# ScalarE makes 21 more taps of a depthwise convolution, and one row of u moves out of a weight slot

**Trace summary.** One profiled execution on the slowest core, in us unless ns is written; L12 is line 12 of the kernel. 1 busy time (PEld: TensorE's weight loads), 2 busy tenths in 40 slices (PEclk: granted clock), 3 DMA queues, 4 the chain that ended last, 5 costly groups with the idle time before them and its releaser, 6 DMA issues.

```text
span 729.7 us, 12346 instructions; the slowest of 8 cores (721.0 to 729.7 us)
## 1 busy us (share of the span) xinstructions
PE 678.8 (93%) x4407; PEld 607.4 (83%) x4407; DVE 463.5 (64%) x724; ACT 355.8 (49%) x652; POOL 56.1 (8%) x92
## 2 busy tenths in 40 slices
PE   0789999999999989979999999999999799899996
PEld 0344678998898979979999999999999798788885
DVE  2544789868998798526433444322219997788885
ACT  4535755865566487114302111370036837577762
POOL 0000000011111100100011111100000000022000
PEclk9999999999999999989999999999999999999999
DMA  8996102267756666699899999999996607799980
GB/s 228 302 336 186 35 2 65 66 147 169 164 162 162 192 203 201 185 308 318 295 322 340 321 335 336 341 323 337 339 329 234 229 30 222 255 334 344 344 318 29
DMA packets 34794, 171.26 MB, mean 235 GB/s; under 512 B 3728, under 2 KB 7984, under 8 KB 21168
## 3 DMA queue, kind: packets, MB, share of 16 engines
q1 hardware_dynamic: 22736, 126.30, 54.4%
q0 software_dynamic: 11520, 41.95, 18.7%
q10 hardware_dynamic: 480, 2.24, 1.2%
HBM read 169.93 MB, written 0.54 MB: 234 GB/s over the span
## 4 chain that ended last, share of the span: by engine, by line
PE 59%; DVE 15%; issue 10%; DMA 10%; ACT 4%; SPq 1%; DVEq 0%; ACTq 0%; POOLq 0%
PE PS L831 9%; PE PS L818 9%; PE PS L851 6%; PE PS L864 6%; DMA ring<-units 6%; PE PS L793 5%; DMA adar<-ada 4%; PE PS L741 4%; DVE arena L1484 4%; PE PS L724 4%; PE PS L593 3%; PE PS L577 2%; PE PS L912 2%; DVE adar L1330 2%; DVE xw L1510 2%
## 5 line engine op out<-in xcount | busy, mean ns | idle before, releaser
L1330 DVE SCALAR_TENSOR_TENSOR adar<-adar,csil 128x1024 f32<-128x1024 f32 x66 | 80.3, 1219 | 27.7 <-DMA adar<-ada 27.6
L503 POOL DMA_DIRECT2D adar<-ada x66 | 35.0, 530 | 523.3 <-DVE adar L1330 454.9
L1484 DVE SCALAR_TENSOR_TENSOR arena<-arena,few_s 128x1152 f32<-128x1152 f32 (+1 forms) x88 | 69.2, 849 | 2.3 <-ACT arena L1026 1.7
L608 PE MATMUL PS<-u_low,ring_parts 128*128 128x450 f32 x192 | 70.3, 366 | 0.0
L1663 DVE SCALAR_TENSOR_TENSOR sm<-PS,mod,sm 128x158 f32<-128x158 f32 (+1 forms) x32 | 11.0, 364 | 74.2 <-PE PS L831 45.4
L1214 ACT ACTIVATE wd<-sm 128x158 f32<-128x158 f32 (+1 forms) x32 | 9.6, 320 | 93.9 <-DVE sm L1663 93.9
L831 PE MATMUL PS<-big,ring 128*128 128x158 f32 x384 | 52.3, 297 | 0.0
L1774 DVE TENSOR_TENSOR w_lo<-ring,w_hi 128x2048 fp32r<-128x2048 f32 x20 | 45.8, 2292 | 9.6 <-ACT w_hi L1229 9.5
L831 PEld LDWEIGHTS PS<-big,ring 128*128 128x128 f32 x384 | 51.9, 189 | 0.0
L1229 ACT ACTIVATE w_hi<-ring 128x2048 fp32r<-128x2048 f32 x20 | 38.4, 1920 | 11.4 <-PE PS L864 6.4
L741 PE MATMUL PS<-arena,ring 128*128 128x158 f32 x256 | 37.7, 311 | 3.8 <-DMA ring<-units 3.8
(11 more groups left out here) (305 smaller groups left out, 1576.6 us busy)
## 6 DMA issues: line engine op xcount, KB each, us to landing
ring<-units SPq DMA_DIRECT2D x77, 1024.0 KB, 11.0
adar<-ada POOLq DMA_DIRECT2D x66, 512.0 KB, 7.1
big<-units SPq DMA_DIRECT2D x28, 1024.0 KB, 10.6
prod<-ada POOLq DMA_DIRECT2D x14, 512.0 KB, 16.8
big<-xT SPq DMA_DIRECT2D x8, 675.0 KB, 13.1
ring<-units SPq DMA_DIRECT2D x8, 512.0 KB, 4.8
abc<-acsD SPq DMA_DIRECT2D x8, 316.0 KB, 7.1
prod<-wb SPq DMA_DIRECT2D x2, 512.0 KB, 27.8
```

The source lines that it names most:

```text
L503: pool.dma_start(dst, ada[n]).then_inc(full, 16)
L608: pe.matmul(PS[:, b, 0:SEG], w_high[:, k, :], low, start=False, stop=False)
L1330: dve.scalar_tensor_tensor(out=w, in0=w, scalar=1.0, in1=csil[:, :], op0=ALU.mult, op1=ALU.mult, accum_out=mod[:, t:t + 1]).then_inc(S["ad ...
L1484: ins = dve.scalar_tensor_tensor(out=dst, in0=src, scalar=w, in1=dst, op0=ALU.mult, op1=ALU.add)
```

**Old kernel.**

| what | value |
|---|---|
| median of 3 runs | 727.96 us |
| the profiled execution: its time, its span | 731.63 us, 729.7 us |
| PE busy | 678.8 us (93%) |
| DVE busy | 463.5 us (64%) |
| ACT busy | 355.8 us (49%) |
| DMA, mean over the span | 235 GB/s |

**Task.**

```python
def hybrid_mixer(u, ...):                       # layer 0
    z, xbc, dt_raw, uv = jnp.split(u @ w_in, [o1, o2, o3], axis=-1)
    ...                                         # SSD scan of xbc in both directions -> y
    y = y * jax.nn.silu(z)
    gate_u, v = jnp.split(jax.nn.gelu(uv), 2, axis=-1)
    v = layernorm(v, sg_ln_g, sg_ln_b)
    ...
    return jnp.concatenate([y_ssd, y_sg], axis=-1) @ w_out

def conformer_conv(u, w_pw1, b_pw1, w_dw, b_dw, ln_g, ln_b, w_pw2, b_pw2):   # layer 1
    a = u @ w_pw1 + b_pw1
    a = a[..., :CONF_WIDTH] * jax.nn.sigmoid(a[..., CONF_WIDTH:])
    a = dwconv_centred(a, w_dw, b_dw)           # 31 taps, one filter per channel
    a = jax.nn.silu(layernorm(a, ln_g, ln_b))
    return a @ w_pw2 + b_pw2
```

**Change tried.** The row of the own-window third moves from the ring into a small buffer of its own, so both upper slots come free as soon as the last x group of the first third in order has ended, and every v, z, gu and out unit takes the slots in the order 1, 0, 2, 3. In the convolution, ScalarE makes the first 10 taps of tile 0, the first tap of tile 2 and the first 10 taps of tile 4 as well, and adds the bias in tap 0 of every tile; VectorE's products of tiles 0, 2 and 4 shrink to 21, 30 and 21 taps, and the last addition of the tree has no bias. VectorE adds up tile 1 ahead of gate value 5 instead of behind it.

```diff
@@ -170,8 +170,8 @@
     UNIT_END[UNIT_NO["w2_0", _j]] = UNIT_END[UNIT_NO["w2_0", _j + 1]]
 
 FREE_U = UNIT_NO["out", 0]
-EARLY_SLOTS = [j % RING0 for j in range(KT)] + [0] + [1, 0] * (KT // 2) + [1, 0, 2, 1] + [0, 2, 3, 1] + [0, 2, 3, 1]
-LATE_SLOTS = [0, 2, 3, 1, 4, 5]
+EARLY_SLOTS = [j % RING0 for j in range(KT)] + [0] + [1, 0] * (KT // 2) + [1, 0, 2, 3] + [1, 0, 2, 3] + [1, 0, 2, 3]
+LATE_SLOTS = [1, 0, 2, 3, 4, 5]
 assert len(EARLY_SLOTS) == FREE_U
 SLOT, LOADS = [], []
 _had = {}
@@ -185,10 +185,10 @@
     PREV.append(_of.get(_s))
     _of[_s] = _u
 
-LEFT_BY = {UNIT_NO["v", 2]: ("X", KT - 1, 0), UNIT_NO["z", 2]: ("v", 3, 2)}
-
-
-ROWS_IN = ([("arena", k) for k in range(3)] + [("adar", k) for k in range(2)] + [("zt", 0), ("ring", KT), ("prod", KT)],
+LEFT_BY = {UNIT_NO["v", 2]: ("X", KT - 1, 1), UNIT_NO["v", 3]: ("X", KT - 1, 1)}
+
+
+ROWS_IN = ([("arena", k) for k in range(3)] + [("adar", k) for k in range(2)] + [("zt", 0), ("own", 0), ("prod", KT)],
            [("ring", k) for k in range(KT)], [("prod", k) for k in range(KT)])
 ROW_RUNS = (((6, 7), (7, 8), (3, 5), (5, 6), (0, 3)), ((0, KT),), ((0, KT),))
 HIGH_AT = (7, 1, 2)
@@ -223,7 +223,7 @@
 
 DIAG_TILES, DIAG_BANKS = (6, 7), (7, 4)
 ADDED = (0, 2, 1, 4, 3, 5)
-BY_ACT = (1, 3, 5)
+TAPS_BY_ACT = {0: 10, 1: CW, 2: 1, 3: CW, 4: 10, 5: CW}
 TAPS_IN = {0: 0, 2: 0, 4: 0, 1: 1, 3: 2, 5: 1}
 SUMMED = (0, 2, 1, 4, 3, 6, 5, 7)
 
@@ -280,6 +280,7 @@
 
 
     ring = sb("ring", [P, RING0, UNIT])
+    row_of_own = sb("row_of_own", [P, SEG])
     adar = sb("adar", [P, ADA_OWN, D])
     big = sb("big", [P, KT * COLS])
     u = big[:, :].rearrange("p (k c) -> p k c", c=COLS)
@@ -377,7 +378,7 @@
 
     u_low = part("u_low", [P, KT, COLS], "big")
     ring_parts = part("ring_parts", [P, RING0, UNIT], "ring")
-    rows = {"ring": part("ring_rows", [P, KT + 1, SEG], "ring", 2 * UNIT), "prod": part("prod_rows", [P, KT + 1, SEG], "prod"),
+    rows = {"ring": part("ring_rows", [P, KT, SEG], "ring", 2 * UNIT), "own": part("own_row", [P, 1, SEG], "row_of_own"), "prod": part("prod_rows", [P, KT + 1, SEG], "prod"),
             "arena": part("arena_rows", [P, 3, SEG], "arena"), "adar": part("adar_rows", [P, 2, SEG], "adar", 2 * D),
             "zt": part("zt_rows", [P, 1, SEG], "zt")}
 
@@ -1267,28 +1268,34 @@
             def products(t, t0, t1):
 
                 act.wait_ge(read_by["dve"], READ["pa", t][1])
-                if TAPS_IN[t] == TAPS_IN[1] and t > 1:
-                    act.wait_ge(S["c_ready"], ADDED.index(1) + 1)
+                if t > 1:
+                    act.wait_ge(S["c_ready"], ADDED.index({2: 0, 3: 0, 4: 2, 5: 1}[t]) + 1)
                 for tap in range(t0, t1):
-                    ins = act.activation(taps[TAPS_IN[t]][:, tap, :], ap[:, t, tap:tap + P], ACT.Identity, scale=col("w_dw", tap * KT + t))
-                if t1 == CW:
+                    bias = col("b_dw", t) if tap == 0 else 0.0
+                    ins = act.activation(taps[TAPS_IN[t]][:, tap, :], ap[:, t, tap:tap + P], ACT.Identity, scale=col("w_dw", tap * KT + t), bias=bias)
+                if t1 == TAPS_BY_ACT[t]:
                     ins.then_inc(S["tile_by_act"], 1)
 
             sigmoid(0)
+            products(0, 0, 10)
             sigmoid(1)
-            products(1, 0, 8)
+            products(1, 0, 13)
             sigmoid(2)
-            products(1, 8, 19)
+            products(1, 13, 27)
             sigmoid(3)
-            products(1, 19, CW)
+            products(2, 0, 1)
+            products(1, 27, CW)
+            products(3, 0, 8)
             sigmoid(4)
-            products(3, 0, 10)
+            products(3, 8, 22)
             sigmoid(5)
-            products(3, 10, 21)
+            products(3, 22, CW)
+            products(4, 0, 7)
             sigmoid(6)
-            products(3, 21, CW)
+            products(4, 7, 10)
+            products(5, 0, 5)
             sigmoid(7)
-            products(5, 0, CW)
+            products(5, 5, CW)
             for i, t in enumerate(DIAG_TILES):
                 act.wait_ge(S["last_done"], i + 1)
                 act.activation(cT[:, t, :], PS[:, DIAG_BANKS[i], 0:P], ACT.Identity, bias=col("b_dw", t)).then_inc(S["last_ready"], 1)
@@ -1712,24 +1719,27 @@
             def products(t):
 
                 dve.wait_ge(read_by["dve"], READ["pa", t][1])
-                src = ap[:, t, 0:P]
-                windows = bass.AP(src.tensor, src.offset, [list(src.ap[0]), [1, CW], [1, P]])
-                first = PAR["w_dw"] + t
-                weights_ = par[:, first:first + (CW - 1) * KT + 1:KT].unsqueeze(2).to_broadcast([P, CW, P])
-                steps.mark(dve.tensor_tensor(taps[TAPS_IN[t]][:, :, :], windows, weights_, ALU.mult))
+                t0 = TAPS_BY_ACT[t]
+                src = ap[:, t, t0:t0 + P]
+                windows = bass.AP(src.tensor, src.offset, [list(src.ap[0]), [1, CW - t0], [1, P]])
+                first = PAR["w_dw"] + t0 * KT + t
+                weights_ = par[:, first:first + (CW - 1 - t0) * KT + 1:KT].unsqueeze(2).to_broadcast([P, CW - t0, P])
+                steps.mark(dve.tensor_tensor(taps[TAPS_IN[t]][:, t0:, :], windows, weights_, ALU.mult))
+
+
+            ACT_ENDS = (0, 2, 1, 3, 4, 5)
 
             def add_taps(t):
 
-                if t in BY_ACT:
-                    dve.wait_ge(S["tile_by_act"], BY_ACT.index(t) + 1)
+                dve.wait_ge(S["tile_by_act"], ACT_ENDS.index(t) + 1)
+                steps.settle()
                 p = taps[TAPS_IN[t]]
-                steps.settle()
                 steps.mark(dve.tensor_tensor(p[:, 0:15, :], p[:, 0:15, :], p[:, 16:31, :], ALU.add))
                 for n in (8, 4, 2):
                     steps.settle()
                     steps.mark(dve.tensor_tensor(p[:, 0:n, :], p[:, 0:n, :], p[:, n:2 * n, :], ALU.add))
                 steps.settle()
-                dve.scalar_tensor_tensor(out=cT[:, t, :], in0=p[:, 0, :], scalar=col("b_dw", t), in1=p[:, 1, :], op0=ALU.add, op1=ALU.add).then_inc(S["c_ready"], 1)
+                dve.tensor_tensor(cT[:, t, :], p[:, 0, :], p[:, 1, :], ALU.add).then_inc(S["c_ready"], 1)
 
             dve.wait_ge(S["ada_used"], N_ADA - N_ADA0 - MODS_END)
             gate_values(0)
@@ -1741,8 +1751,8 @@
             gate_values(3)
             add_taps(2)
             gate_values(4)
+            add_taps(1)
             gate_values(5)
-            add_taps(1)
             products(4)
             gate_values(6)
             add_taps(4)

```

**After the run.** Faster: a run takes 0.98% less time than it did.

In the first measurement the changed kernel takes 0.9902 of the time of before (interval 0.9877 to 0.9926): 720.79 and 721.79 us against 727.69 to 729.33. So the gain is 5 to 7 us.

The account below looks back on a forecast made before the run. The prediction took TensorE to set the end in both places, the gating projections and the convolution. Gains of 5.4 and 1.4 us summed to 6.8 us, so 721.2 us, between 718.8 and 724.6.

Parts of the forecast that it names:

- TensorE waits 3.8 us for the third gating unit (the third z unit), and its clock falls: Gating projections: the unit, fetched only after the last value group, takes 12.05 us; TensorE waits 3.8 us, clock 0.50.
- Of 6.7 us lost in the gating projections 1.3 stay as shorter waits, so the slots gain 5.4 us: Gating projections: earlier fetches recover 5.4 of about 6.7 us; full DMA engines leave 1.3 us of waits.
- Half of the 2.9 us that VectorE saves on taps lies ahead of gate value 6, which comes 1.5 us sooner, and the convolution gains 1.4 us: Depthwise convolution: VectorE loses 21 taps, 2.9 us; gate value 6 ends near 579.1 instead of 580.6, gain 1.4 us.
- TensorE waits 3.8 us before the diagonal matmuls: Depthwise convolution: TensorE waits 3.8 us on gate value 6 before the diagonal matmuls, in the kernel before the change.
- ScalarE takes the 21 taps (6.2 us) without ending later: Depthwise convolution: 21 taps at 0.295 us, 10 fitting where ScalarE idles before the second sigmoid; end near 586.5 as now.
- Everything later is paced by TensorE and shifts along: Stages behind the gating and convolution: TensorE sets their pace, so the summed gain of 6.8 us reaches the end.

**Why the prediction was right in its total and wrong in its parts.**

The main cause of the measured gain is VectorE's shorter work ahead of gate value 6 in the convolution: TensorE's diagonal matmuls begin 2.3 us sooner after the input projection, and the clock drop behind their wait is gone, which gives 0.9 us more. With the convolution's part alone the kernel took 723.25 us, 0.9945 of before (4.0 us less); with the slots' part alone 726.16 us, 0.9982 (1.3 us less, within its interval of nothing). With both it took 0.9902 in one measurement and 0.9926 in another, 5 to 7 us less, so the slots brought 1.3 to 3.1 us and the convolution 4.0. The forecast, 721.2 us, lies there, but it had 5.4 us for the slots and 1.4 us for the convolution. Its two errors cancelled, which was luck.

- TensorE waits 3.8 us for the third gating unit (the third z unit), and its clock falls: right. The wait and the low clock behind it vanish as soon as that unit no longer needs the slot with the row of u. Only three of the eight cores had it as one wait of 3.5 to 4.0 us, though; the other five waited in two or more pieces. Over the eight cores the gating stretch falls from 48.2 us (47.3 in another profile with the old slots) to 43.7 to 44.7.
- Of 6.7 us lost in the gating projections 1.3 stay as shorter waits, so the slots gain 5.4 us: this step failed. The forecast looked for the remaining wait at the first gu unit, which came in time. It left out of its sum that the same queue is given the 632 KB load of h (the window of the input x) between the second and the third gu unit. The third one then takes 15 to 19 us from request to landing where TensorE needs it after some 15 (12.93 us of matmuls and 2.15 us of sums), and TensorE waits 0.3 to 4.4 us, depending on the core. This late unit was there before the change on five of the eight cores (15.5 to 20.0 us to land), but not on the three, among them the one whose trace the forecast read, that had waited once and long (3.5 to 4.0 us) for the third z unit. The time is that of the slowest core: over all runs the mean core gained 2.5 us by the slots alone, the slowest 1.4. With h asked for two units later, and nothing else changed, no core waited for a gating unit in the full change (0.9892 of before, against 0.9902 and 0.9926: 0.7 to 2.5 us, not clear of the noise), and the slots alone came to 0.9919 instead of 0.9982: 4.6 us (2.3 to 6.9) from the place of one load. DMA: Bandwidth & Descriptors of the Trainium skill, section on queues, rings and completion order, says that each DMA engine takes one queue's descriptors in ring order and goes round between the queues by packets; the runs agree with the first half as far as they go, as the wait went when the order in the one queue was changed (11.9 us instead of 18.23 for the unit on core 5); the second half no run here shows.
- Half of the 2.9 us that VectorE saves on taps lies ahead of gate value 6, which comes 1.5 us sooner, and the convolution gains 1.4 us: failed, too small. All three shortened products lie ahead of it. The stretch from the input projection (its second channel tile) to the first diagonal matmul fell by 2.3 to 2.4 us on every core (34.1 to 31.7 or 31.8). In the profile tile 4's product took 2.95 us for 21 taps against 4.29 for 31, 1.34 us; only tile 0's saving partly hid behind the second sigmoid, since gate value 1 came 0.65 us sooner. The final additions without bias took 0.29 us each against 0.35. The last sum of the convolution followed: from the input projection to the next projection the stage shrank by 3.3 us (58.4 to 55.1). With 9 taps each of tiles 0 and 4 back on VectorE the stretch was 33.5 us and the kernel took 0.9969 of before, so these 18 taps make 2.4 of the 3.3 us.
- TensorE waits 3.8 us before the diagonal matmuls: true, but the forecast gave no price to the clock behind it. After that wait the granted clock was 0.74 and 0.63 in the first 5 us on core 4, and the 62 diagonal matmuls took 15.7 us on six cores and 16.8 on two; after the change TensorE waits 1.4 us, the clock stays at 1.00, and they take 14.1 (571.49 to 585.57 us). What this saves can't all be cashed, since VectorE's last sum then ends last (TensorE waits 0.65 us for it); the part behind gate value 6 fell by 0.9 us, from 24.3 to 23.4. TensorE: Matmul & The Clock Gate of the Trainium skill, part 1, names 1.2 and 2.4 GHz as the two levels; the trace agrees, with 0.50 at the lowest (behind the wait in the gating of the kernel before) and 1.00 in the windows without a fall; a value between them, such as 0.63, then reads as the mean of a window with both.
- ScalarE takes the 21 taps (6.2 us) without ending later: right. Its busy time rose by 6.5 us (355.8 to 362.3) and no product of its own was late on the path: its last product ended at 579.0 us and VectorE began to add that tile up at 582.2.
- Everything later is paced by TensorE and shifts along: right on the mean of the cores. The 187.0 us between the gating and the convolution are the same with every variant, and the last stretch, from the second convolution projection to the end, was 123.5 to 124.1 us in seven of the eight profiles (125.3 with the slots alone and h later, which was not followed up).

Left open: the stretches of the convolution fell by 3.3 us and the time of that part alone by 4.0 (2.6 to 5.5), which is within the interval; the slots' gain on the mean core (2.5 us) is less than their stretch shows (3.4 to 4.3); why the third gu unit comes later on some cores than on others was not tested, nor whether h would hold it up from another queue.

**What to carry to other kernels.**

When a buffer comes free sooner, list everything that its queue carries up to the next places where the engine needs a unit, small loads too: with a 632 KB load in its old place the slots alone gained 1.3 us, with it two units later 5.9. On several cores, read a stage on all of them, because the slowest core sets the time and an average gain may be missing there. A wait of TensorE can have a second price behind it in the clock, so a wait cut from 3.8 to 1.4 us can be worth more than the difference (here 0.9 us behind the wait), until another engine ends last. Look at the granted clock behind each wait, as its length alone did not tell: it fell after one of 2.3 us and not after one of 3.5.

**What the runs showed of the hardware.**

- Before the diagonal matmuls TensorE's clock stayed at 1.00 after a wait of 1.4 us, and fell after 3.8 us (0.74, 0.63 on core 4). After 3.2 us, with 18 taps back on VectorE, it fell on seven cores (0.63, 0.72 on core 5) and stayed at 1.00 on one. How long it stayed low differed between cores with the same wait of 3.8 us: the 62 matmuls took 15.7 us on six cores of the kernel before and 16.8 us on two (0.50 for the first 5 us on core 3).
- Before the third gu unit the length of the wait did not decide either: after 3.5 us the clock stayed at 1.00 (changed kernel, core 5), and after 2.3 us it fell to 0.64 and 0.79 (18 taps back on VectorE, core 3). The stretches behind each wait (length, busy us of PE, PEld, DVE, ACT, POOL, then clock, DMA share, GB/s), the changed kernel first:

```profile
338.70:341.50 2.80, 2.72 (x20) 2.75 (x21) 1.51 (x6) 0.25 (x1) 0.00 (x0) 1.00 1.03 350
341.50:344.50 3.00, 3.00 (x24) 3.00 (x23) 0.00 (x0) 1.64 (x3) 0.00 (x0) 1.00 0.90 333
```

```profile
337.00:340.00 3.00, 2.84 (x13) 2.88 (x14) 2.44 (x8) 0.27 (x1) 0.00 (x0) 0.64 0.99 350
340.00:343.00 3.00, 3.00 (x20) 3.00 (x19) 0.00 (x0) 1.59 (x2) 0.00 (x0) 0.79 0.98 363
```

- A 1 MB unit took 12.05 us from request to landing at the head of the gating (kernel before, core 4) and 15 to 19 us behind the load of h (changed kernel), in a stretch in which the DMA engines were full at 297 to 366 GB/s.
- Two kernels that are the same up to there, the one before and the one with the changed convolution alone, began the value projections at 261.9 and 259.8 us on the mean of the cores in their profiles.
